# Loading rows of x inside the mixing stage, and mixing by pairs, in a decoder layer on 8 cores

### What does this kernel compute?

```python
h = rms_norm(x, norm_mix)
z = h @ w_in
aq, ak, av, mqk, mv, mo, mi, mf, ga, gm = split_cols(z)
att = diff_attention(aq, ak, av, lam, slopes)     # 8 heads, causal, ALiBi, two softmaxes each
att = rms_norm(att, attn_norm) * (1.0 - lam_init)
hm = mlstm(mq, mk, mv, mi + b_igate, mf + b_fgate)  # 4 heads
hm = rms_norm(hm, mlstm_norm) * sigmoid(mo)
y = sigmoid(ga) * (att @ w_attn_br) + sigmoid(gm) * (hm @ w_mlstm_br)
x = x + y @ w_out
...                                                # cross-attention to 256 memory tokens
x = x + square(relu(rms_norm(x, norm_mlp) @ w_up)) @ w_down
return rms_norm(x, norm_final)
```

### What does the change do?

The rows of x for tiles 4 to 15 are no longer loaded when the score products have passed their place in SBUF, but in front of the value weights 0, 4 and 8. Mixing goes by pairs: mix f, mix f+1, values f, values f+1. The first two tiles of key weights of a group are absorbed at the end of the group before, and not ahead of the last two `own` units; within the front, a step that uses the whole array isn't placed between `own` units but among the whole-array steps. The softmax of a set comes after the next finished `own` product, the last place has 7 `own` units in place of 6, and the last `weight` transposes stand side by side in two banks of their own, with two `own` units after them.

```diff
--- before.py
+++ after.py
@@ -99,7 +99,7 @@
        for first, width in ((0, PAIR), (PAIR, BLK), (PAIR + BLK, BLK))])
 
 
-OWN_BEFORE = (5, 4, 4, 3, 3, 3, 6, 4, 4, 3, 6)
+OWN_BEFORE = (5, 4, 4, 3, 3, 3, 6, 4, 4, 3, 7)
 SET_UNITS = range(2, 2 + SETS * GROUPS)
 BEHIND = {
     ("in", 2): [("gate_pre",), ("conv", 0), ("conv", 1), ("gate_post",)],
@@ -110,6 +110,7 @@
     ("set", 1, 0): [None, ("weight", 0, 0), None, ("weight", 0, 1)],
     ("set", 1, 3): [("w_split", 0)],
 }
+OFF_ARRAY = ("gate_pre", "conv", "gate_post", "silu", "mq_conv", "mq_silu", "lam", "w_split")
 FIRST = {}
 for _n, _o in enumerate(OWN):
     FIRST.setdefault(_o[0], _n)
@@ -146,6 +147,11 @@
     return "fold0" if n < FIRST["abr"] else f"fold{n % 2}"
 
 
+def weight_bank(s, g):
+
+    return ("fold1", "aux1")[g] if s == LAST_SET else "fold0"
+
+
 def absorb_bank(k):
 
     return ("aux1", "fold1")[k % 2]
@@ -162,7 +168,7 @@
     def __init__(self):
         self.steps, self.units, self.turns, self.at = [], [], {}, {}
         self.release, self.counted, self.split_to = {}, 0, 0
-        self.later, self.unfolded = [], None
+        self.later, self.unfolded, self.in_front, self.rows_before = [], None, False, {}
         self.build()
         self.ring()
 
@@ -252,8 +258,10 @@
             self.counted += 1
             self.release[unit] = (None, self.counted)
 
-    def slot(self):
-
+    def slot(self, between=False):
+
+        if between and self.later and self.later[0] is not None and self.later[0][0] not in OFF_ARRAY:
+            return
         if self.later:
             step = self.later.pop(0)
             if step is not None:
@@ -278,7 +286,9 @@
         kind, weight, column, b, nk, width = OWN[n]
         for i in range(first, units_of(n) if end is None else end):
             self.add("own", n, i, unit=self.unit(weight, deep(n) * i, deep(n), column + b * width, width, 1 if kind in ("mq", "down") else 2))
-            if not self.fold_left():
+            if self.in_front:
+                self.slot(between=True)
+            elif not self.fold_left():
                 self.slot()
             if i == units_of(n) - 1 and kind != "down":
                 self.unfolded = n
@@ -311,28 +321,38 @@
         for k in range(GROUP * j, GROUP * (j + 1)):
             if k + AHEAD < GROUP * (j + 1):
                 self.absorb(s, k + AHEAD, unit)
+                self.slot()
             self.add("akey", s, k)
             if not self.fold_left():
                 self.slot()
-        if j == GROUPS - 1:
-            for t in reversed(range(NT)):
-                self.add("score", s, t)
+        if j < GROUPS - 1:
+            return self.open_unit(s, j + 1)
+
+    def open_unit(self, s, j):
+
+        self.units.append(("w_keys", s, j, 0, 0, 0))
+        unit = len(self.units) - 1
+        for k in range(GROUP * j, GROUP * j + AHEAD):
+            self.absorb(s, k, unit)
+        return unit
+
+    def scores(self, s):
+
+        for t in reversed(range(NT)):
+            self.add("score", s, t)
 
     def front(self):
 
-        taken = FIRST["q"] * 8
+        taken, unit, self.in_front = FIRST["q"] * 8, None, True
         for place, count in enumerate(OWN_BEFORE):
             head = 2 + place
             s, j = divmod(place - SET_UNITS.start, GROUPS)
-            unit = None
             for left in range(count, 0, -1):
                 if head < MH and left == min(count, SPLIT_AHEAD):
                     self.split(head * GROUPS + AHEAD)
-                if place in SET_UNITS and left == (3 if (s, j) == (1, 0) else 2):
-                    self.units.append(("w_keys", s, j, 0, 0, 0))
-                    unit = len(self.units) - 1
-                    for k in range(GROUP * j, GROUP * j + AHEAD):
-                        self.absorb(s, k, unit)
+                if place in SET_UNITS and j == 0 and left == (3 if s else 2):
+                    self.fold_left()
+                    unit = self.open_unit(s, j)
                 if place == 0 and left == count - 1:
                     self.add("x_sums")
                 if place == 0 and left == count - 3:
@@ -342,12 +362,14 @@
                 n, i = divmod(taken, 8)
                 self.own(n, i, i + 1)
                 taken += 1
-                if s == SETS and left == count - 2:
+                if s > 0 and j == 0 and i == 7:
+                    self.scores(s - 1)
+                if s == SETS and left == count - 1:
                     self.add("join", LAST_SET, 0)
                     self.add("join", LAST_SET, 1)
-                if s == SETS and left == 2:
+                if s == SETS and left == 3:
+                    self.fold_left()
                     self.add("weight", LAST_SET, 0)
-                if s == SETS and left == 1:
                     self.add("weight", LAST_SET, 1)
             if s == SETS:
                 break
@@ -355,11 +377,12 @@
             if head < MH:
                 self.key(head)
             else:
-                self.set_unit(s, j, unit)
+                unit = self.set_unit(s, j, unit)
             self.later += BEHIND.get(("after", head), [])
             if (s, j) == (LAST_SET, 2):
                 self.add("x_cut", 0)
                 self.add("x_cut", 1)
+        self.in_front = False
         return taken
 
     def drain(self):
@@ -399,13 +422,16 @@
         taken = self.front()
         self.drain()
         self.add("w_split", 1)
-        for f in range(KD + 2):
-            if f + 2 < KD:
-                self.add("x_cut", f + 2)
-            if f >= 2:
-                self.add("values", f - 2, unit=self.unit("w_values", f - 2, 1, 0, UNIT))
-            if f < KD:
+        for first in range(0, KD, 2):
+            for f in (first, first + 1):
                 self.add("mix", f)
+                if f + 2 < KD:
+                    self.add("x_cut", f + 2)
+            for f in (first, first + 1):
+                unit = self.unit("w_values", f, 1, 0, UNIT)
+                self.add("values", f, unit=unit)
+                if f % GROUP == 0 and f < KD - GROUP:
+                    self.rows_before[unit] = f // GROUP + 1
         self.add("mem_load")
 
         self.add("att_norm")
@@ -481,7 +507,7 @@
     "mweight": lambda p: [("fold0", True)],
     "absorb": lambda s, k: [(absorb_bank(k), True)],
     "akey": lambda s, k: [("key0", k == 0), ("key1", k == 0), ("aux0", k == 0)],
-    "weight": lambda s, g: [("fold0", True)],
+    "weight": lambda s, g: [(weight_bank(s, g), True)],
     "mix": lambda f: [(f"key{f % 2}", True), (f"aux{f % 2}", True)],
     "values": lambda k: [("fold1", k == 0), ("fold0", k == 0)],
     "att": lambda: [("key0", True)],
@@ -759,6 +785,9 @@
             def load_x(c):
                 load(x_raw[c][:].rearrange("p k t -> p (k t)"), x_all[c], x_loaded[c])
 
+            def load_rows(c):
+                load(x_nat[c][:].rearrange("p t d -> p (t d)"), x_rows[c], nat_loaded[c])
+
             for u in range(len(PLAN.units)):
 
                 if u == 0:
@@ -782,10 +811,12 @@
                     load(lam_in[:].rearrange("p a d -> p (a d)"), lam_rows, lam_loaded)
                 for stage in PLAN.preceded.get(u, ()):
                     if stage.startswith("last"):
-
                         c = int(stage[4:])
                         wait_akey(sp, LAST_SET, GROUP * c + GROUP - 1)
-                        load(x_nat[c][:].rearrange("p t d -> p (t d)"), x_rows[c], nat_loaded[c])
+                    if stage == "last0":
+                        load_rows(0)
+                if u in PLAN.rows_before:
+                    load_rows(PLAN.rows_before[u])
                 slot, freed, _ = PLAN.slots[u]
                 if freed is None or isinstance(freed, str) and freed.startswith("last"):
                     pass
@@ -803,7 +834,7 @@
 
                     sp.wait_ge(used["fold0"], at[("mweight", 1)]["fold0"] + 1)
                 elif freed == "weight11":
-                    sp.wait_ge(used["fold0"], at[("weight", LAST_SET, 1)]["fold0"] + 1)
+                    sp.wait_ge(used["aux1"], at[("weight", LAST_SET, 1)]["aux1"] + 1)
                 elif freed == "memory":
                     sp.wait_ge(mem_ss_ready, 2)
                 else:
@@ -1049,11 +1080,12 @@
                 elif step == "weight":
 
                     s, g = numbers
-                    open_bank("fold0", key)
+                    name = weight_bank(s, g)
+                    open_bank(name, key)
                     pe.wait_ge(heads_ready, 2 * s + g + 1)
                     for j in range(NT - 2 * g):
-                        ins = nc.tensor.transpose(bank["fold0"][:, j * P:(j + 1) * P], joined[g][:, j * P:(j + 1) * P], ident[:])
-                    ins.then_inc(full["fold0"], 1)
+                        ins = nc.tensor.transpose(bank[name][:, j * P:(j + 1) * P], joined[g][:, j * P:(j + 1) * P], ident[:])
+                    ins.then_inc(full[name], 1)
 
                 elif step == "mix":
 
@@ -1430,7 +1462,8 @@
```

(10 more changed lines are left out.)

### What did one profiled run look like?

One profiled execution on the slowest core, in us unless ns is written; L12 is line 12 of the kernel. 1 busy time (PEld: TensorE's weight loads), 2 busy tenths in 40 slices (PEclk: granted clock), 3 DMA queues, 4 the chain that ended last, 5 costly groups with the idle time before them and its releaser, 6 DMA issues.

```text
span 867.4 us, 9368 instructions; the slowest of 8 cores (862.7 to 867.4 us)
## 1 busy us (share of the span) xinstructions
PE 741.7 (86%) x4086; PEld 400.5 (46%) x4086; DVE 184.2 (21%) x341; ACT 140.8 (16%) x236; POOL 10.0 (1%) x10
## 2 busy tenths in 40 slices
PE   8999999999988999979999999966666866666665
PEld 4455667757655888426455433311112311133333
DVE  4565741162153222251001211000000000000000
ACT  5434312131132222220001011000000100000000
POOL 1000000000000000030000000000000000000000
PEclk9999999999999999999999999999999999999999
DMA  8999989999999968999999999999999999999995
GB/s 277 330 342 344 332 282 306 340 314 328 326 341 345 316 218 263 320 340 342 347 325 340 339 347 330 344 340 344 336 339 342 343 342 337 343 344 340 337 342 195
DMA packets 39928, 281.91 MB, mean 325 GB/s; under 512 B 4432, under 2 KB 4944, under 8 KB 5968
## 3 DMA queue, kind: packets, MB, share of 16 engines
q1 hardware_dynamic: 39456, 278.96, 95.3%
q10 hardware_dynamic: 432, 2.36, 0.9%
HBM read 280.78 MB, written 0.52 MB: 324 GB/s over the span
## 4 chain that ended last, share of the span: by engine, by line
PE 58%; DMA 36%; DVE 2%; SPq 1%; ACT 1%; issue 1%; ACTq 0%
DMA ring<-w_stream 35%; PE acc L913 22%; PE key L1041 6%; PE fold L1095 3%; PE key L1145 3%; PE key L1161 3%; PE aux L1025 2%; PE key L978 2%; PE key L980 2%; PE key L979 2%; PE fold L1025 2%; PE acc L910 2%; PE aux L1041 1%; PE aux L1076 1%; PE aux L1075 1%; PE aux L1077 1%
## 5 line engine op out<-in xcount | busy, mean ns | idle before, releaser
L913 PE MATMUL acc<-ring,hid 128*64 128x256 f32 (+1 forms) x768 | 125.6, 458 | 67.3 <-DMA ring<-w_stream 65.1
L913 PE MATMUL acc<-ring,normT 128*64 128x512 f32 (+1 forms) x576 | 125.1, 575 | 35.4 <-DMA ring<-w_stream 35.4
L913 PEld LDWEIGHTS acc<-ring,hid 128*64 128x64 f32 x768 | 51.2, 136 | 136.6 <-DMA ring<-w_stream 99.0
L913 PEld LDWEIGHTS acc<-ring,normT 128*64 128x64 f32 x576 | 38.3, 136 | 116.8 <-issue 61.0
L913 PE MATMUL acc<-ring,h_own 128*64 128x512 f32 x384 | 89.7, 608 | 0.0
L913 PEld LDWEIGHTS acc<-ring,h_own 128*64 128x64 f32 x384 | 25.8, 138 | 47.3 <-issue 46.3
L1330 ACT ACTIVATE part<-acc 128x512 f32<-128x512 f32 (+1 forms) x17 | 9.9, 584 | 226.2 <-PE acc L913 226.2
L1902 DVE TENSOR_TENSOR y_rows<-acc,x_rows 128x256 f32<-128x256 f32 (+1 forms) x3 | 1.5, 513 | 190.6 <-PE acc L913 190.6
L1655 DVE TENSOR_TENSOR relu<-relu,rs_own 128x512 f32<-128x512 f32 x8 | 5.5, 693 | 147.8 <-ACT relu L1347 147.8
L1041 PE MATMUL key<-xg_hi,q_hi 128*128 128x512 f32 (+2 forms) x96 | 33.8, 352 | 0.0
L1095 PE MATMUL fold<-ring,mixed 128*64 128x128 f32 (+1 forms) x384 | 31.1, 312 | 0.0
(11 more groups left out here) (278 smaller groups left out, 875.8 us busy)
## 6 DMA issues: line engine op xcount, KB each, us to landing
ring<-w_stream SPq DMA_DIRECT2D x255, 1024.0 KB, 27.8
x_raw<-x_all SPq DMA_DIRECT2D x4, 1024.0 KB, 14.0
x_nat<-x_rows SPq DMA_DIRECT2D x4, 1024.0 KB, 7.0
memg<-mem_all ACTq DMA_DIRECT2D x2, 1024.0 KB, 15.0
ring<-w_stream SPq DMA_DIRECT2D x2, 512.0 KB, 31.2
x_ext<-x_own SPq DMA_DIRECT2D x1, 608.0 KB, 19.0
choice<-tables SPq DMA_DIRECT2D x1, 274.0 KB, 27.4
distance<-tables SPq DMA_DIRECT2D x1, 256.0 KB, 28.6
```

The lines of the kernel that those rows point to most:

```text
L913: ins = nc.tensor.matmul(bank[acc][e * TOK:(e + 1) * TOK, 0:half], src[:, k, :], w[:, e * half:(e + 1) * half], start=k == 0, stop=k == nk ...
```

### What were the times without the change?

| what | value |
| --- | --- |
| time of the kernel, median of 3 runs | 908.76 us (883.97 to 946.59) |
| the profiled execution's own time | 869.24 us |
| its span on the slowest core | 867.4 us (the cores lie from 862.7 to 867.4) |
| TensorE matmuls busy | 741.7 us, 86% of the span |
| VectorE, ScalarE busy | 184.2 us, 140.8 us |
| moved by DMA | 281.91 MB, mean 325 GB/s |
| chain that ended last | PE 58%, DMA 36%, DVE 2% |
| largest entry of the chain by line | DMA ring<-w_stream, 35% |

### What was expected?

Weight transfers were taken to bound the kernel from the end of mixing on, TensorE's path before that. Savings of 5 us in waits, about 2 at mixing and about 2 in the front sum to 9 us; predicted 898 us, 866 to 915.

### What happened to the run time?

New time over old: 1.0081, so slower.

The change made the kernel slower: 879.84 us (median of 20 runs, 877.99 to 882.72) against 874.13 us for the kernel before (20 runs now). The ratio is 1.0081, interval [1.0069, 1.0092]. The profiled execution took 879.39 us, its slowest core 877.6 us, 10.2 us more than before.

A forecast was written before the change was run, and what follows sets the result against it.

The forecast's parts named there:

- the sum of what TensorE saves: TensorE up to the end of mixing: 5 us of waits, about 2 from paired mixing, about 2 in the front; 9 us.
- fewer changes between half-array and whole-array work: In the front: six merged visits to the half-array matmuls, each costing 0.16 us beyond its length, save about 2 us.
- The row loads were worth 0: Three row loads of 1,024 KB, about 3.1 us each, moved from the front into the queue's slack at mixing: worth about 0.
- The rival named for a slower end: At mixing: rows queued behind weights land late, three stalls of some 7 us, end at 925 us; slower by over 2%: 0.07.
- the end follows TensorE's end of mixing: The end lies a fixed amount of transfer behind TensorE's last mixing steps; only shortening TensorE's path up to there moves it.
- a queue that has caught up at mixing: Around mixing the weight ring is full and TensorE frees slots; 7.9 and 5.0 us of transfer time go unused.

### Why was the prediction wrong?

**Main cause.** In the front, the change bars the steps decay, forget, mscore and mweight of the mLSTM branch from between the `own` units (the products for the core's own tokens, which use half of TensorE's array) and packs them among the score products, which use the whole array. They take turns in one bank, each waiting for VectorE or ScalarE to read the one before, and that read stands in VectorE's queue behind the split of the next queries, which waits for the running score product. On the slowest core TensorE waits 10.5 us there in five waits, and its clock falls: 0.78, 0.84 and 0.83 in the three stretches from 100 to 175 us, where it was 1.00. As the clock falls to half, that is (0.22 + 0.16 + 0.17) × 25 × 2, about 27 us at 1.2 GHz. The last score product of the first four heads ends at 195.5 us instead of 174.1 us: 21.4 us lost. The products up to there are the same (829 and 830 in the traces), but TensorE is busy with them for 181.8 us instead of 171.5 us, 10.3 us longer at the lower clock; nearly all of the rest is the 10.5 us of waits. This packing alone, put into the kernel before, cost 2.3% (915.53 against 894.6 us; 1.3% on the four cores that it slowed least), and with it undone the changed kernel was faster than the one before (887.1 against 894.6 us, neither with an interval). That is the cause, shown from both sides. Within it, the split into waits and clock is an estimate from the traces: with the five waits filled by products, TensorE was never idle and the clock of 110 to 180 us stayed at 0.98 instead of 0.89.

The Trainium skill, "TensorE: Matmul & The Clock Gate", section "What's actually happening", says that the array's clock is gated between two levels by how busy the array has lately been. The runs agree: 0.98 with the waits filled by products, 0.89 with TensorE idle in them, on the same core.

**The step that failed** is the sum of what TensorE saves, 9 us. It counted the whole-array steps put together only as fewer changes between half-array and whole-array work, "about 2" us in the front, and as no cost. The `own` units between them had also been time in which VectorE and ScalarE read the shared bank. The term that was missing is 21.4 us, more than twice the whole forecast gain.

**The number lay in the forecast range by luck.** The forecast of 898 us, 866 to 915 us, started from 908.76 us, the median of three runs of the kernel before. Over 20 runs that kernel takes 874.13 us, so the start was 34.6 us too high. The measured 879.84 us falls into the range for that reason, while the forecast change, 1% faster, came out as 0.8% slower. Two figures of the forecast also do not follow from its own terms: 908.76 less 9 is 899.8 and not 898 us, and three stalls of 7 us on top of 898 us give 919 and not 925 us.

**The row loads were worth 0, as predicted.** The forecast was that loading twelve of the sixteen tiles of x later, at mixing, is worth nothing, as TensorE doesn't wait for the queue in the front. Moved alone they gave a ratio of 0.9995 [0.9974, 1.0016]; with them put back the changed kernel was still at 1.014 of before. The rival named for a slower end, rows that land after their tile is due and stall mixing, did not occur: no wait for rows of x appeared. The kernel got slower for a reason that the prediction had not named.

**The savings of TensorE came, and were about as large as forecast.** Three stretches of the slowest core show it:

| stretch | before | after | saved |
| --- | --- | --- | --- |
| second set of heads, end of set to end of set | 174.06 to 253.50 | 195.50 to 272.86 | 2.1 us |
| softmax, weights, up to the first mix | 253.50 to 272.78 | 272.86 to 287.11 | 5.0 us |
| mixing and values | 272.78 to 349.83 | 287.11 to 361.97 | 2.2 us |

The second holds seven `own` units now instead of six, 1.7 us of work that is no longer done later. With it the savings are 11.0 us, against 9 forecast: a wait of 1.1 us for a partial result is gone in the first stretch, two of 2.8 and 2.4 us became one of 0.6 us in the second, and a pair of mixing takes 9.35 us instead of 9.66. On this core they gave back half of the 21.4 us; 10.4 us are left, and the span grew by 10.2 us.

**That the end follows TensorE's end of mixing**, a step of the forecast that rests on a queue that has caught up at mixing, is not borne out for the changed kernel. The sum above fits the slowest core (mixing ended 12.1 us later, less 1.7 us for the unit done ahead), but not all of them: on cores 0 and 1 mixing ended 6.5 and 7.6 us later, 4.8 and 5.9 us without that unit, and their spans grew by 9.7 and 10.3 us. The queue now stands idle at 100 to 175 us (190 GB/s against 313) and shows no idle stretch behind 175 us until the end. By this, what TensorE saves behind 175 us may no longer move the end of the changed kernel, and the close fit on the slowest core may be chance. That is argued from the rates and was not tried.

### What carries over to other kernels?

Where steps pass one PSUM bank back and forth with VectorE, other TensorE work between them is not only in the way: here it hid the reads. Before packing steps of one kind together, list for each what reads its bank, and what stands ahead of that read in the reader's queue. A short wait of TensorE can cost more than its length, since the clock may fall behind it: 10.5 us of waits cost 21.4 us on the slowest core of the timed chip, and 9.3 us cost 14.2 us on a core of another. And a slack that is only moved, like the queue's from mixing to the front, is no gain: look at which stretch of the queue is idle last.

### What was not expected of the hardware?

- The granted clock fell from 1.00 to 0.50 behind a single wait of 2.1 us: a forget step of two products took 1.92 us behind it, 1.05 us in the kernel before, and the clock stood at 0.50 from 115 to 125 us, with a second wait of 2.1 us inside. On another chip the same step behind the same wait took 1.12 us, and the clock fell some 2 us after the wait.
- The kernel before had a mean granted clock of 0.99 on the chip of its profile and of 0.91 to 0.95 on the chips of the experiments, where it took 894.6 and 897.1 us instead of 874.13 us. On the latter the clock was low also where TensorE never waited: 0.81 from 100 to 110 us in the changed kernel, at 10.00 us busy of 10. The Trainium skill, "TensorE: Matmul & The Clock Gate", section "Seeing it yourself", tells of a peak-current limiter that holds a die at 13/16 of the clock once three of its cores run dense matmuls. The 0.81 there agrees with it; the timed chip, with all eight cores at the same work, stood at 1.00 from 100 to 110 us and doesn't.
